# Eight tiles of x turned by DMA transposes instead of TensorE, and twelve loads requested by ScalarE

## The chip, the cores and the metric

The kernel runs on the 8 cores of one Trainium2 chip, one prompt of the batch and 16 of the 128 sample rows on each, with no traffic between the cores. The metric is device microseconds of the slowest core. TensorE does the matrix products and, before the change, all transposes; VectorE, ScalarE and GpSimd work element by element; SyncE only requests DMAs. DMAs are requested by SyncE and ScalarE (the hardware queues) and by GpSimd (the software queue), and 16 DMA engines carry them all out. x is loaded in tiles of 128 tokens by 1024 features, 512 KB each in float32.

## The reference

One layer and a final norm. For x of 2048 tokens by 1024 features on each core (and 16 sample rows):

```
mod = silu(c) @ w_ada + b_ada;  shift, scale, gate = split(mod, 3)
h = rmsnorm(x, norm_gain) * (1 + scale) + shift
z = h @ w_in;  a, ga, u, v, gb, ma, mb = split(z)
ya = pool_mixer(a) * silu(ga)
yb = spatial_gate(u, v) * silu(gb)
merged = sigmoid(ma) * (ya @ w_branch_a) + sigmoid(mb) * (yb @ w_branch_b)
y = rmsnorm(x + gate * (merged @ w_out), final_gain)
```

The products run over features, so h is needed with features on the partitions: 16 tiles of normalised x have to be transposed.

## The kernel before, in words

One list, `order`, holds the stages of the whole kernel; each of the five engines has a program that walks through the list and emits its own part of every stage, with semaphore waits. So the place of a stage in the list sets its place in every engine's stream, and each engine runs its stream in order.

The stages that the change touches come early. For tile t, `("X", t)` is the load of x (requested by SyncE, L1034) and ScalarE's Square with a row sum (L571); `root` is GpSimd's reciprocal root of the mean square (L940, L942), for one tile or a pair; `xn` is VectorE's scaling into a bfloat16 tile (L740). Eight such tiles, `xn[0]` to `xn[7]`, are used in turn. `("T", b)` transposes the four tiles of block b (512 tokens) on TensorE into PSUM (L399; for block 1 in two pairs, L386), and `("E", b)` copies them to `hT` on VectorE (L786; L780 for block 1). hT holds x normalised and turned, 1024 features by 16 + 2048 columns.

`("a", g, b)` multiplies the 512 columns of block b with group g of the `a` weights (L441): 8 products of 128 x 128 by 512 (for block 1 in two halves of 256 columns, for block 0 in two halves of the feature range). Those weights are scaled by 1 + scale first, in stages `("wa", half)`: the float32 weights come in two DMAs of 1 MB (L1042, semaphores d_wa0 and d_wa1), VectorE scales four of their eight slices (L761) and ScalarE the other four (L577). ScalarE also copies each result of `a` out of PSUM (L591).

`("W", name)` is GpSimd's request for a weight (L966 to L969); `shift0`, `shift1` and `v` are requested behind the root of tiles 6 and 7. `("mod", "shift", half)` are TensorE's products with the shift weights (L419), which stand behind the first two groups of `a` of block 3. Behind them come the last two groups, `("R", b)`, which puts scale and shift on hT, and the `v` products (L452, L463), which read hT.

`Waits` leaves out a wait that an engine has already passed. `up` and `at` count semaphore values in a first pass over the same program.

Of the kernel before, what the change touches and what calls it, by code (L numbers as in the profile page):

```python
# [10 lines left out]
T = 2048  # L11
# [12 lines left out]
SAMPLE = 16  # L24
# [23 lines left out]
class Count:  # L48
# [5 lines left out]
    def up(self, sem, key, by=1):  # L54
        self.total[sem] = self.total.get(sem, 0) + by
        self.place[sem, key] = self.total[sem]
        return by

    def at(self, sem, key):
        return self.place.get((sem, key), 1)  # L60
# [25 lines left out]
def emit(count):  # L86
# [38 lines left out]
    def sb(name, shape, dt, at):  # L125
        return nc.alloc_sbuf_tensor_at(name, list(shape), dt, offset=at)


    hT = sb("hT", [128, 8, NCOL], BF16, O_HT)
# [6 lines left out]
    x_in = ([sb(f"xin{t}", [128, D], F32, O_UG + t * 4096) for t in range(4)]  # L136
            + [sb(f"xin{t}", [128, D], F32, O_SGA + (t - 4) * 4096) for t in range(4, 8)]
            + [sb(f"xhi{t}", [128, D], F32, O_XHI + (t - 8) * 4096) for t in range(8, 16)]
            + [sb("xins", [NS, D], F32, O_TEMP + 8192)])
# [4 lines left out]
    for n, name in enumerate(WEIGHTS):  # L144
        at_ = O_RING + (n % N_SLOT) * SLOT
# [44 lines left out]
    xn = [sb(f"xn{i}", [128, D], BF16, (O_TEMP if i < 4 else O_UG) + i % 4 * 2048) for i in range(8)]  # L190
# [39 lines left out]
    def s(name):  # L230
        if name not in S:
            S[name] = nc.alloc_semaphore(name)
        return S[name]

    up, at = count.up, count.at
# [23 lines left out]
    order = [("const", "first"), ("c",), ("W", "scale0"), ("W", "scale1"), ("const", "negh")]  # L259
    for t in (0, 1, 2, 3, SAMPLE):  # L260
        order += [("X", t), ("root", t, t + 1), ("xn", t)]
    order += [("T", 0), ("T", "s"), ("warm", 10, 0), ("E", 0), ("E", "s"), ("mod", "scale", 0), ("mod", "scale", 1), ("wa", 0)]
    order += [("a", g, 0, 0) for g in range(4)] + [("wa", 1)]

    def pair(t):
        return [("root", t, t + 2), ("xn", t), ("xn", t + 1)]
# [2 lines left out]
    order += [("T", 1, 0), ("E", 1, 0)] + pair(6) + [("W", "shift0"), ("W", "shift1"), ("W", "v")]  # L269
    order += [("a", g, 1, 0) for g in range(3)] + [("T", 1, 1), ("E", 1, 1), ("a", 3, 1, 0)]  # L270
    order += [("X", 8), ("X", 9)] + pair(8) + [("X", 10), ("X", 11)] + pair(10) + [("a", 0, 1, 1), ("a", 1, 1, 1)]
    order += [("X", 12), ("a", 2, 1, 1), ("T", 2), ("E", 2), ("X", 13)] + pair(12) + [("a", 3, 1, 1), ("X", 14), ("X", 15)]
    order += pair(14) + [("wa", "s"), ("a", 0, 2), ("a", 1, 2), ("T", 3), ("E", 3), ("a", 2, 2), ("a", 3, 2), ("a", 0, 3), ("a", 1, 3)]
    order += [("mod", "shift", 0), ("mod", "shift", 1), ("R", 0), ("a", 2, 3), ("a", 3, 3), ("R", "s"), ("R", 1), ("a", "s"), ("R", 2), ("R", 3)]
    for b in range(4):
        if b == 3:
# [41 lines left out]
    x_order = [k[1] for k in order if k[0] == "X" and k[1] < SAMPLE]  # L318
    rows = {t: 128 for t in range(16)} | {SAMPLE: NS}
# [6 lines left out]
    def columns(t):  # L326

        return slice(0, NS) if t == SAMPLE else slice(NS + t * 128, NS + (t + 1) * 128)
# [4 lines left out]
    def x_rows(t):  # L333
        return xs if t == SAMPLE else xp[t * 128:(t + 1) * 128, :]

    def pe_program(e):
        pe = Waits(e)
# [30 lines left out]
        for stage, *at_ in order:  # L368
# [8 lines left out]
            elif stage == "T" and at_[0] == 1:  # L377

                pair = at_[1]
                views = [bank(("T", 1, pair, q), "xh", (1, pair, q))[:, :].bitcast(BF16) for q in range(2)]  # L380
                for i in range(2):
                    t = 4 + 2 * pair + i
# [5 lines left out]
            elif stage == "T":  # L388
                b = at_[0]
# [4 lines left out]
                for i in range(4):  # L394
                    t = 4 * b + i
# [35 lines left out]
            elif stage == "a":  # L431
# [4 lines left out]
                r0, r1 = (256 * part[0], 256 * part[0] + 256) if b == 1 else (0, 512)  # L436
                c0 = NS + b * 512
                for k in ks:
                    pe.wait_ge(s("xh"), at("xh", (1, part[0], k // 4) if b == 1 else (b, k // 2)))
                    pe.wait_ge(s("waD" if k % 2 == 0 else "waA"), at("waD" if k % 2 == 0 else "waA", k))  # L440
                    ins = e.matmul(bk[:, r0:r1], slot_of["a"][:, k, g * 128:(g + 1) * 128], hT[:, k, c0 + r0:c0 + r1],  # L441
                                   start=k == 0, stop=k == 7)
# [10 lines left out]
            elif stage == "v":  # L453
                t = at_[0]
# [20 lines left out]
            elif stage == "u":  # L475
                g, p = at_
# [8 lines left out]
            elif stage == "sgu":  # L485
                g, b = at_
# [6 lines left out]
            elif stage == "gb":  # L493
                g, p = at_
                feature_major(("gb", g, p), "gb", g, p, "sgb", (g, p))
            elif stage == "ga":
                g, p = at_
# [40 lines left out]
            elif stage == "out" and at_[0] != "fg":  # L538
                t, hh = at_
# [7 lines left out]
    def act_program(e):  # L547
        act = Waits(e)
# [3 lines left out]
            return bank_of[key]  # L552

        for stage, *at_ in order:
            if stage == "c":
                act.wait_ge(s("d_c"), 16)
                e.activation(cT[:, :, :], cT_f[:, :, :], AF.Silu).then_inc(s("silu_c"), up("silu_c", 0))
            elif stage == "X":
                t = at_[0]
                P = rows[t]  # L560
                act.wait_ge(s(f"d_x{t}"), 16)
                if t < SAMPLE:
                    n = x_order.index(t)
                    out = xn[n % 8]
# [4 lines left out]
                else:  # L569
                    out = xn_s  # L570
# [7 lines left out]
            elif stage == "R" and at_[0] != "s":  # L578
                b = at_[0]
# [6 lines left out]
            elif stage == "a" and at_[0] != "s" and at_[2:] != [0]:  # L586
                g, b = at_[:2]
# [4 lines left out]
            elif stage == "v" and len(at_) == 1:  # L592
                t = at_[0]
# [7 lines left out]
            elif stage == "vn":  # L601
                t = at_[0]
# [4 lines left out]
                out = vn_s[:, :] if t == SAMPLE else vn[:, t, :]  # L607
# [6 lines left out]
            elif stage == "u":  # L614
                g, p = at_
# [4 lines left out]
            elif stage == "gb":  # L620
                g, p = at_
# [6 lines left out]
            elif stage == "ga":  # L628
                g, p = at_
# [29 lines left out]
            elif stage == "out" and at_[0] not in ("rows", "fg"):  # L659
                t, hh = at_  # L660
# [19 lines left out]
            elif stage == "fin":  # L680
                t = at_[0]
# [347 lines left out]
    def sp_program(e):  # L1029
        sp = Waits(e)  # L1030
        for stage, *at_ in order:
            if stage == "X":
                t = at_[0]
                e.dma_start(out=x_in[t][0:rows[t], :], in_=x_rows(t)).then_inc(s(f"d_x{t}"), up(f"d_x{t}", 0, 16))  # L1034
                if t == 0:
                    e.dma_start(out=ident_f[:, :], in_=k_ident).then_inc(s("d_ident"), up("d_ident", 0, 16))
                elif t == 1:
# [21 lines left out]
            elif stage == "vn" and at_[0] >= 15:  # L1059
                t = at_[0]  # L1060
# [33 lines left out]
            elif stage == "fin":  # L1094
                t = at_[0]
                out = yp[t * 128:(t + 1) * 128, :]
# [12 lines left out]
    with nc.Block() as block:  # L1109
        block.tensor(pe_program)  # L1110
        block.scalar(act_program)
        block.vector(dve_program)
        block.gpsimd(pool_program)
        block.sync(sp_program)
# [3 lines left out]
def build():  # L1118
    count = Count()
    emit(count)  # L1120
    count.total = {}
    return emit(count)
# [62 lines left out]
```

## Time and profile before

| what | us |
|---|---|
| median of 3 runs | 435.65 |
| lowest and highest of the runs | 435.01 to 436.04 |
| span of the profiled execution, slowest core (core 0) | 434.0 |
| spans of the eight cores in it | 431.6 to 434.0 |
| TensorE busy, of the span | 401.7 (93%) |
| VectorE, ScalarE, GpSimd busy | 237.7, 181.8, 117.7 |

The span reaches from the first to the last instruction of a core; for the profiled execution no total beside it is printed, and the runs' times contain what lies around the span as well. The mean granted clock of TensorE in the profiled execution is 0.986 to 0.997 on the eight cores. In the rows below, PE is TensorE, PEld its weight load, DVE VectorE, ACT ScalarE, POOL GpSimd, SP SyncE; SPq and ACTq are DMA requests on those engines. Times are microseconds from the span's start unless a column says ns. The granted clock is a share of the full 2.4 GHz.

### The profile page before, as it was taken

To read this page: it belongs to the slowest core of one execution; us is meant where nothing else is said; L and a number is where in the kernel's file an instruction comes from. 1 tells how busy PE (TensorE), PEld (TensorE's weight loads), DVE (VectorE), ACT (ScalarE), POOL (GpSimd) and SP (SyncE) were. 2 spreads that over 40 slices of the span, in tenths; PEclk is the share of its full clock that TensorE was granted. 3 is DMA by queue.
4 is the path that set the end of the run, shared out by engine and by line. 5 is a ranking of instruction groups with operands and counts; after the bars stand their busy time and mean duration, and the time that the engine had idled before them with its cause. 6 is when DMAs were issued, how large, how long until landed. Compare 5 with 4: busy or idle time off the path is not lost.

```text
span 434.0 us, 7360 instructions; the slowest of 8 cores (431.6 to 434.0 us)
## 1 busy us (share of the span) xinstructions
PE 401.7 (93%) x2410; PEld 217.5 (50%) x2424; DVE 237.7 (55%) x409; ACT 181.8 (42%) x323; POOL 117.7 (27%) x157
## 2 busy tenths in 40 slices
PE   0269999999999999999999999999999999999993
PEld 0244745444555665555555555554555555444441
DVE  0252665567788896943232322323327567788885
ACT  0616746887533333333222222221212222577775
POOL 1310640266810962200322212141113232300000
PEclk9997999999999999999999999999999999999998
DMA  8999996759994240093070000069720231397344
GB/s 166 213 294 339 237 166 120 185 67 153 179 157 63 32 69 2 0 138 57 3 102 2 0 2 0 2 87 164 175 111 0 72 124 54 74 302 310 149 164 173
DMA packets 28057, 51.07 MB, mean 118 GB/s; under 512 B 1522, under 2 KB 18290, under 8 KB 28004
## 3 DMA queue, kind: packets, MB, share of 16 engines
q0 software_dynamic: 17744, 18.88, 31.6%
q1 hardware_dynamic: 10132, 31.46, 22.4%
q8 instruction: 20, 0.33, 0.3%
q10 hardware_dynamic: 144, 0.26, 0.2%
q14 instruction: 17, 0.14, 0.1%
HBM read 60.65 MB, written 9.28 MB: 161 GB/s over the span
## 4 chain that ended last, share of the span: by engine, by line
PE 78%; DMA 6%; DVE 5%; POOL 4%; issue 4%; ACT 2%; DVEq 0%; POOLq 0%; ACTq 0%
PE pbk L365 39%; PE pbk L544 11%; PE pbk L516 6%; PE pbk L521 6%; DMA w_scale<-w_ada 6%; PE pbk L463 5%; PE pbk L441 4%; DVE psw L713 2%; PE pbk L528 1%; PE pbk L536 1%; DVE apool L722 1%; PE pbk L503 1%; PE pbk L452 1%; PE pbk L399 1%; POOL psumT L994 1%
## 5 line engine op out<-in xcount | busy, mean ns | idle before, releaser
L1021 POOL TENSOR_TENSOR mergedT<-sma,smb 128x412 bf16<-128x412 bf16 (+1 forms) x40 | 41.9, 1049 | 141.8 <-DVE smb L883 141.8
L880 DVE TENSOR_TENSOR sma<-pbk,sma 128x412 bf16<-128x412 f32 (+1 forms) x40 | 23.5, 588 | 98.3 <-PE pbk L516 97.4
L365 PE MATMUL pbk<-hT,w_ma 128*128 128x412 bf16 (+1 forms) x320 | 62.4, 338 | 0.0
L365 PE MATMUL pbk<-hT,w_mb 128*128 128x412 bf16 (+1 forms) x320 | 62.4, 337 | 0.0
L645 ACT ACTIVATE sma<-pbk 128x412 bf16<-128x412 f32 (+1 forms) x40 | 20.6, 515 | 95.7 <-PE pbk L365 95.5
L544 PE MATMUL pbk<-w_out,mergedT 128*128 128x512 bf16 x250 | 54.9, 379 | 0.3
L365 PEld LDWEIGHTS pbk<-hT,w_ma 128*128 128x128 bf16 x320 | 31.0, 98 | 25.2 <-issue 0.9
L365 PEld LDWEIGHTS pbk<-hT,w_mb 128*128 128x128 bf16 x320 | 31.2, 97 | 24.7
L544 PEld LDWEIGHTS pbk<-w_out,mergedT 128*128 128x128 bf16 x256 | 25.0, 98 | 30.1
L441 PE MATMUL pbk<-hT,w_a 128*128 128x512 bf16 (+1 forms) x156 | 31.8, 356 | 3.1 <-DVE w_a L761 1.6
L516 PE MATMUL pbk<-sga,w_bab 128*128 128x412 bf16 (+1 forms) x160 | 34.5, 337 | 0.0
L521 PE MATMUL pbk<-ug,w_bab 128*128 128x412 bf16 (+1 forms) x160 | 34.4, 338 | 0.0
L647 ACT ACTIVATE smb<-pbk 128x412 bf16<-128x412 f32 (+1 forms) x40 | 20.6, 515 | 31.5 <-PE pbk L365 31.5
L365 PE MATMUL pbk<-hT,w_ga 128*128 128x412 bf16 (+1 forms) x160 | 31.2, 337 | 0.0
L365 PE MATMUL pbk<-hT,w_gb 128*128 128x412 bf16 (+1 forms) x160 | 30.1, 337 | 0.0
L365 PE MATMUL pbk<-hT,w_u 128*128 128x412 bf16 (+1 forms) x160 | 28.8, 337 | 0.0
L399 PE MATMUL pbk<-ident_b,xn 128*128 128x128 bf16 x96 | 8.5, 247 | 20.2 <-DVE xn L740 20.0
L1013 POOL TENSOR_TENSOR ug<-ug,sgb 128x412 bf16<-128x412 bf16 (+1 forms) x20 | 19.8, 1006 | 25.6 <-DVE ug L851 20.0
L463 PE MATMUL pbk<-w_v,hT 128*128 128x512 bf16 (+1 forms) x118 | 26.1, 379 | 0.1
L883 DVE TENSOR_TENSOR smb<-pbk,smb 128x412 bf16<-128x412 f32 (+1 forms) x40 | 23.5, 588 | 4.2
L441 PEld LDWEIGHTS pbk<-hT,w_a 128*128 128x128 bf16 x160 | 15.6, 102 | 17.4 <-issue 8.7
L521 PEld LDWEIGHTS pbk<-ug,w_bab 128*128 128x128 bf16 x160 | 15.6, 98 | 12.3
(155 smaller groups left out, 539.5 us busy)
## 6 DMA issues: line engine op xcount, KB each, us to landing
xin<-xp SPq DMA_DIRECT2D x8, 512.0 KB, 16.1
xhi<-xp SPq DMA_DIRECT2D x8, 512.0 KB, 17.8
w_f<-w_out SPq DMA_DIRECT2D x2, 2048.0 KB, 11.3
xlo<-xp SPq DMA_DIRECT2D x8, 512.0 KB, 9.7
yp<-xhi SPq DMA_DIRECT2D x8, 512.0 KB, 5.8
yp<-xlo SPq DMA_DIRECT2D x7, 512.0 KB, 2.6
w_scale<-w_ada POOLq DMA_DIRECT2D x2, 1024.0 KB, 21.9
wa_f<-w_in SPq DMA_DIRECT2D x2, 1024.0 KB, 25.5
```

The lines of the kernel that those rows point to most:

```text
L365: ins = e.matmul(bk[:, 0:c1 - c0], w[:, k, j * 128:(j + 1) * 128], hT[:, k, c0:c1], start=k == 0, stop=k == 7)
L441: ins = e.matmul(bk[:, r0:r1], slot_of["a"][:, k, g * 128:(g + 1) * 128], hT[:, k, c0 + r0:c0 + r1], start=k == 0, stop=k == 7)
L463: ins = e.matmul(bk[0:P, :], hT[:, k, columns(t)], slot_of["v"][:, k, :], start=k == 0, stop=k == 7)
L516: ins = e.matmul(bk[:, 0:c1 - c0], w[:, 0, c, j * 128:(j + 1) * 128], sga[:, c, c0:c1], start=c == 0, stop=c == 3)
L521: ins = e.matmul(bk[:, 0:c1 - c0], w[:, 1, c, j * 128:(j + 1) * 128], ug[:, c, c0:c1], start=c == 0, stop=c == 3)
L544: ins = e.matmul(bk[:, :], mergedT[:, k, columns(t)], slot_of[f"out{hh}"][:, k, :], start=k == 0, stop=k == 7)
L645: e.activation(sma[n % 3][:, 0:w], bk[:, 0:w], AF.Sigmoid).then_inc(s("sma"), up("sma", (i, p)))
L647: e.activation(smb[n % 3][:, 0:w], bk[:, 0:w], AF.Sigmoid).then_inc(s("smb"), up("smb", (i, p)))
L880: e.tensor_tensor(sma[n % 3][:, 0:w], bk[:, 0:w], sma[n % 3][:, 0:w], ALU.mult).then_inc(s("t1"), up("t1", (i, p)))
L883: e.tensor_tensor(smb[n % 3][:, 0:w], bk[:, 0:w], smb[n % 3][:, 0:w], ALU.mult).then_inc(s("t2"), up("t2", (i, p)))
L1013: e.tensor_tensor(ug[:, g, c0:c1], ug[:, g, c0:c1], sgb[gb_order.index((g, p)) % 3][:, 0:c1 - c0], ALU.mult).then_inc(s("yb"), up("yb", (g ...
L1021: e.tensor_tensor(mergedT[:, i, c0:c1], sma[n][:, 0:c1 - c0], smb[n][:, 0:c1 - c0], ALU.add).then_inc(s("merged"), up("merged", (i, p)))
```

## The change

Block 2 and block 3 (tiles 8 to 15) lose their stages T and E. A new stage `("TD", t)` makes SyncE wait for the normalised tile and request a DMA transpose from `xn` to the tile's 128 columns of hT; the `a` products of these blocks wait for the four transposes of their block. The loads of x tiles 4 to 15 leave SyncE: stages `("load x", 4, 8)` and `("load x", 8, 16)` put them on ScalarE, the first behind the five Squares of tiles 0 to 3 and the sample rows, with a wait for the first half of the `a` weights, the second behind ScalarE's scaling of the second half. SyncE still requests the loads of tiles 0 to 3 and of the sample rows.

```diff
@@ -259,8 +259,9 @@
     for t in (0, 1, 2, 3, SAMPLE):
         order += [("X", t), ("root", t, t + 1), ("xn", t)]
+    order += [("load x", 4, 8)]
     order += [("T", 0), ("T", "s"), ("warm", 10, 0), ("E", 0), ("E", "s"), ("mod", "scale", 0), ("mod", "scale", 1), ("wa", 0)]
-    order += [("a", g, 0, 0) for g in range(4)] + [("wa", 1)]
+    order += [("a", g, 0, 0) for g in range(4)] + [("wa", 1), ("load x", 8, 16)]
@@ -269,8 +270,10 @@
     order += [("X", 8), ("X", 9)] + pair(8) + [("X", 10), ("X", 11)] + pair(10) + [("a", 0, 1, 1), ("a", 1, 1, 1)]
-    order += [("X", 12), ("a", 2, 1, 1), ("T", 2), ("E", 2), ("X", 13)] + pair(12) + [("a", 3, 1, 1), ("X", 14), ("X", 15)]
-    order += pair(14) + [("wa", "s"), ("a", 0, 2), ("a", 1, 2), ("T", 3), ("E", 3), ("a", 2, 2), ("a", 3, 2), ("a", 0, 3), ("a", 1, 3)]
+    order += [("TD", t) for t in (8, 9, 10, 11)]
+    order += [("X", 12), ("a", 2, 1, 1), ("X", 13)] + pair(12) + [("a", 3, 1, 1), ("X", 14), ("X", 15)]
+    order += pair(14) + [("TD", t) for t in (12, 13, 14, 15)] + [("wa", "s")]
+    order += [("a", g, 2) for g in range(4)] + [("a", 0, 3), ("a", 1, 3)]
     order += [("mod", "shift", 0), ("mod", "shift", 1), ("R", 0), ("a", 2, 3), ("a", 3, 3), ("R", "s"), ("R", 1), ("a", "s"), ("R", 2), ("R", 3)]
@@ -436,7 +439,11 @@  (TensorE)
                 for k in ks:
-                    pe.wait_ge(s("xh"), at("xh", (1, part[0], k // 4) if b == 1 else (b, k // 2)))
+                    if b < 2:
+                        pe.wait_ge(s("xh"), at("xh", (1, part[0], k // 4) if b == 1 else (b, k // 2)))
+                    else:
+                        for t in range(4 * b, 4 * b + 4):
+                            pe.wait_ge(s(f"d_xT{t}"), 16)
@@ -552,7 +559,11 @@  (ScalarE)
-            if stage == "c":
+            if stage == "load x":
+                act.wait_ge(s("d_wa0"), 16)
+                for t in range(*at_):
+                    e.dma_start(out=x_in[t][:, :], in_=x_rows(t)).then_inc(s(f"d_x{t}"), up(f"d_x{t}", 0, 16))
+            elif stage == "c":
@@ -1029,9 +1040,14 @@  (SyncE)
-            if stage == "X":
-                t = at_[0]
-                e.dma_start(out=x_in[t][0:rows[t], :], in_=x_rows(t)).then_inc(s(f"d_x{t}"), up(f"d_x{t}", 0, 16))
+            if stage == "TD":
+                t = at_[0]
+                sp.wait_ge(s("xn"), at("xn", t))
+                e.dma_start_transpose(out=hT[:, :, columns(t)], in_=xn[x_order.index(t) % 8][:, :]).then_inc(s(f"d_xT{t}"), up(f"d_xT{t}", 0, 16))
+            elif stage == "X":
+                t = at_[0]
+                if t < 4 or t == SAMPLE:
+                    e.dma_start(out=x_in[t][0:rows[t], :], in_=x_rows(t)).then_inc(s(f"d_x{t}"), up(f"d_x{t}", 0, 16))
```

## Rows read from the trace of the kernel before

**Rows 1.** The page: its first line, and the shares of the chain of waits.

```profile
span 434.0 us, 7360 instructions; the slowest of 8 cores (431.6 to 434.0 us)
PE 78%; DMA 6%; DVE 5%; POOL 4%; issue 4%; ACT 2%; DVEq 0%; POOLq 0%; ACTq 0%
```

**Rows 2.** Groups by line, 41.7 to 73.9 us: count | busy us, mean ns | idle before.

```profile
L786 DVE COPY hT<-pbk 128x1024 bf16<-128x1024 bf16 x8 | 5.0, 684 | 1.7 <-PE pbk L399 1.7
L399 PE MATMUL pbk<-ident_b,xn 128*128 128x128 bf16 x64 | 4.4, 218 | 0.4 <-DVE xn L740 0.2
```

**Rows 3.** Windows: length, busy of PE PEld DVE ACT POOL, PEclk, DMA share, GB/s.

```profile
32.00:34.00 2.00, 1.76 (x5) 0.71 (x6) 0.77 (x3) 0.69 (x2) 0.00 (x0) 0.50 1.01 346
...
41.70:73.90 32.20, 30.34 (x318) 19.81 (x320) 19.07 (x38) 19.78 (x41) 12.43 (x16) 1.00 0.99 185
```

**Rows 4.** Timeline of TensorE: start, length, line, count [idle before <- releaser].

```profile
41.67 1.06 PE L386 MATMUL pbk<-ident_b,xn 128*128 128x128 bf16 x16
43.67 2.94 PE L441 MATMUL pbk<-hT,w_a 128*128 128x256 bf16 x24 [0.94 <-DVE hT L780]
...
53.66 1.04 PE L441 MATMUL pbk<-hT,w_a 128*128 128x256 bf16 x8
...
61.12 7.07 PE L441 MATMUL pbk<-hT,w_a 128*128 128x512 bf16 x31
68.02 1.77 PE L419 MATMUL pbk<-cT,w_shift 128*128 128x17 bf16 x64
```

**Rows 5.** Timeline of SyncE's DMA requests, early and late.

```profile
5.71 1.75 SPq L1042 DMA_DIRECT2D wa_f<-w_in  x2
...
25.23 8.93 SPq L1034 DMA_DIRECT2D xhi<-xp  x8
...
374.90 5.38 SPq L1093 DMA_DIRECT2D xlo<-xp  x8
```

**Rows 6.** Timeline of ScalarE, 431 to 434: the only DMA on its queue.

```profile
431.19 0.37 ACTq L690 DMA_DIRECT2D yp<-xlo  x1
```

**Rows 7.** DMA requests of 5.72 to 6.3 us: count, KB, us to landing.

```profile
wa_f<-w_in SPq DMA_DIRECT2D x1, 1024.0 KB, 24.3
```

**Rows 8.** Timeline of ScalarE: weight copies, first and last part of two Squares.

```profile
33.31 1.33 ACT L577 ACTIVATE w_a<-wa_f,s 128x512 bf16<-128x512 f32 x2 [1.34 <-DMA wa_f<-w_in]
35.59 1.06 ACT L571 ACTIVATE xn<-xin 128x1024 bf16<-128x1024 f32 x1 [0.94 <-DMA xin<-xp]
...
37.75 0.19 ACT L571 ACTIVATION_READ_ACCUMULATOR xn<-xin 128x1 f32 x1
```

**Rows 9.** Timeline of VectorE: normalised tiles 4 and 5, 8 to 11, 14 and 15.

```profile
39.25 1.42 DVE L740 TENSOR_SCALAR xn<-xin,rr 128x1024 bf16<-128x1024 f32 x2 [5.03 <-POOL rr L942]
...
50.09 2.98 DVE L740 TENSOR_SCALAR xn<-xhi,rr 128x1024 bf16<-128x1024 f32 x4 [1.07 <-POOL rr L942]
...
59.11 1.42 DVE L740 TENSOR_SCALAR xn<-xhi,rr 128x1024 bf16<-128x1024 f32 x2 [1.37 <-POOL rr L942]
```

**Rows 10.** DMA of the whole span: a queue (packets, MB, share of 16 engines); requests.

```profile
q1 hardware_dynamic: 10132, 31.46, 22.4%
...
stg_sw<-swt_l SPq DMA_DIRECT2D x1, 256.0 KB, 2.6
stg_pw<-pw_l SPq DMA_DIRECT2D x1, 256.0 KB, 4.7
...
yp<-xlo SPq DMA_DIRECT2D x1, 256.0 KB, 2.2
```

**Rows 11.** Timeline of SyncE: the requests of two of these loads.

```profile
71.62 0.33 SPq L1047 DMA_DIRECT2D stg_sw<-swt_l  x1
...
72.46 0.43 SPq L1049 DMA_DIRECT2D stg_pw<-pw_l  x1
```

**Rows 12.** GpSimd: both requests of shift weights, and the second's time to landing.

```profile
44.99 2.37 POOL L969 DMA_DIRECT2D w_shift<-w_ada  x2
...
w_shift<-w_ada POOLq DMA_DIRECT2D x1, 1024.0 KB, 18.6
```

## Prediction

> **What bounds the kernel now.** I read the chain of waits first: 78% of the span is TensorE [rows 1], so a stretch counts where TensorE is late. The change lies in the stretch 41.7 to 73.9 us, where the rows of x tiles 4 to 15 are turned and multiplied with the `a` weights. TensorE is busy there for 30.34 of 32.20 us at full clock, while the DMA engines show a share of 0.99 and move only 185 GB/s [rows 3]. So TensorE is the bound by itself, with 1.9 us of idle time, and everything behind (shift, `v`, and so on) follows it in the written order: a microsecond gained or lost here should reach the end.
>
> **What is removed.** 64 transposes (4.4 us of TensorE) and 8 copies out of PSUM (5.0 us of VectorE) [rows 2]. If the turned tiles were there at no cost, the 4.4 us would come off TensorE; VectorE's time lies beside TensorE.
>
> **Part 1: ScalarE requests twelve loads.** Before, SyncE had asked for all of them by 34.2 us (25.23 + 8.93) [rows 5], with nobody behind it. ScalarE is in order, so what is behind the requests waits.
> First group: it waits for the first half of the `a` weights, which lands at 5.71 + 24.3 = 30.0 us [rows 5, 7]. Price of a request: 0.37 us from the one DMA of ScalarE's queue [rows 6]; 0.67 from eight x loads late in the kernel (5.38 / 8, from 374.90); 1.12 from eight under load (8.93 / 8) [rows 5]. I take 0.67. Four cost 2.7 us, to 32.7. Behind them stand ScalarE's scaled copies of weights for TensorE's first products, but X4 below is later still, so this costs nothing of its own.
> The second half of the weights (1 MB) now shares the engines with these loads, which were queued behind it before. It landed just ahead of 33.31 [rows 8]. At between its full rate (1 MB in 3.2 us) and half of it, it lands between 33.2 and 36.3; I take 36.3. Two copies follow (1.33 us [rows 8]): 37.7. Then come the second eight requests: 8 x 0.67 = 5.4 us (bounds 3.0 and 8.9), to 43.1. Tiles 4 to 7 have landed by then.
> Now ScalarE squares tiles 4 and 5, in 2.35 us as before (35.59 to 37.94) [rows 8]: 45.5, against 37.94, or 7.5 late. The normalised tile 5 was ready at 39.25 + 1.42 = 40.67 [rows 9], but TensorE took it only at 41.67 [rows 4]: 1.0 us of that is slack. Its transposes and copies take the same 2.0 us to 43.67 [rows 4]; 7.5 - 1.0 = 6.5, less half a microsecond for the first tile of the two, which TensorE can turn while it waits for the second: the `a` products of block 1 start 6.0 us late. Tiles 8 to 11 follow in the same queues; as ScalarE's waits for TensorE shrink on the way, I carry 6.0 on for them too: normalised tile 8 moves from 50.84 to 56.8 and tile 11 from 53.07 to 59.1 (the first and last of four instructions of 0.75 us [rows 9]).
>
> **Part 2: the transposes on the DMA engines.** No row shows such a transfer, so it is bounded. One tile is 128 x 1024 x 2 B = 262 KB. Low: at the 346 GB/s that plain loads reach between 32 and 34 us [rows 3], 0.76 us. High: if its pieces of 128 elements (128 rows by 8 blocks of hT: 1024 of 256 B, 64 to an engine) cost as much as this trace's packets, 0.224 x 434.0 x 16 / 10132 = 0.153 us each on SyncE's queue [rows 10], that is 9.8 us. Between them: two 256 KB loads on the same queue land at 71.62 + 2.6 = 74.2 and 72.46 + 4.7 = 77.2, 3.0 us apart (a small load lies between) [rows 10, 11]. I take 2.0 us for a tile, midway between the low end and these loads, and keep 0.76 and 9.8. Behind the last byte comes a landing time: a 256 KB store alone took 2.2 us, less 0.76 for its bytes: 1.5 us, rounded up [rows 10].
> SyncE asks one after another: tile 8 at 56.8, so tile 11 is in hT at 56.8 + 4 x 2.0 + 1.5 = 66.3, tile 15 at 56.8 + 8 x 2.0 + 1.5 = 74.3. (Tile 15 itself is normalised by 64.3: it came 5.8 us behind the end of block 1's products, 60.53 against 54.70 [rows 4, 9], and these now end at 54.7 - 2.2 + 6.0 = 58.5, as half of the 4.4 us of transposes lay among them and is gone.)
> TensorE's `a` products of block 2 take 6.9 us (32 at 0.216, from 61.12 to 68.02 [rows 4]): 66.3 to 73.2. Block 3 waits for tile 15: 74.3. Before it began at 61.12 + 6.90 / 2 = 64.6. Loss: 9.7 us.
>
> The Trainium skill has two rules on Part 2 that disagree. Its page DMA: Bandwidth & Descriptors (Latency and other measured facts) gives DMA transposes an effective 261 GB/s: an estimate of 1.0 us for a tile, and 440.3 us by the sum here. Its page VectorE: DVE Perf Modes (The three transpose paths) gives 1309 ns for 128 x 128 by DMA against 390 ns on TensorE: eight blocks one after another would be an estimate of 10.5 us for a tile, and 513 us. No run here shows either yet; the first stands beside rival (a) below, the second beside (b), which are worked out from rows.
>
> **What hides.** Behind block 3 come the `shift` products, whose weights must have landed. GpSimd requests them (from 44.99 to 47.36) after tile 7's root, so 6.0 later, and they landed 18.6 us behind [rows 12]: at about 72, with up to 6 us more if the transposes' 2 MB go ahead of them. They are needed at 74.3 + 3.5 = 77.8, so it is covered, barely at the worst. If TensorE's clock falls while it waits from 58.5 to 66.3, as it stood at 0.50, 1.2 GHz, between 32 and 34 us [rows 3], block 2 takes some 3 us more (6 us of it at half speed), of which block 3's wait for tile 15 hides 1.1; I count nothing and keep 1.9 for the range.
>
> **Sum.** The profiled execution has a span of 434.0 us [rows 1]; the median of the runs, 435.65, lies 1.65 above it (launch and end, not changed). 434.0 + 9.7 + 1.65 = 445.4 us.
>
> **Rivals.**
> (a) Short transposes; the late x tiles alone decide. At 0.76 us for a tile, tile 11 is there at 59.1 + 0.76 + 1.5 = 61.4, block 2 ends at 68.3, tile 15 is there before: loss 3.7, 439.3 us. For: the plain loads' rate. Against: the DMA share of 0.99 over the stretch. From 1.7 us a tile down, block 2's products end later than tile 15 lands; I count tiles under 1.2 us here.
> (b) Transposes as dear as packets of their own. At 9.8 us, tile 15 lands at 56.8 + 78.4 + 1.5 = 136.7: loss 72, 508 us. At 4.5 us a tile it is 94.3, loss 29.7, 465.4. I count tiles over 3.5 us here. For: the engines are already at a share of 0.99 with 185 GB/s, so small pieces cost time, not bytes. Against: 0.153 us is a packet's time with others in flight, and of 31.46 MB / 10132 = 3.1 KB each.
> (c) Not slower. Requests at 0.37 us, the second half of the weights not delayed (33.2), 0.76 for a tile: X4 is 2.0 late (34.6 + 8 x 0.37 = 37.6, against 35.59 [rows 8]), block 1 with its slack 1.0 late, ending at 53.5; tile 11 in hT at 53.07 + 2.0 + 0.76 + 1.5 = 57.3; block 2 ends at 64.2, against 64.6: 0.4 gained, 435.3 us, no change that can be told. With requests at nothing, tile 11 is there at 55.3, block 2 ends at 62.2: 2.4 gained, 433.2. It decides from where TensorE's 4.4 us outweigh the late tiles: requests under 0.4 us and tiles under 0.8 at once. Against it: all three ends must be the low ones together.
>
> **How the numbers follow.** Forecast (a tile at 1.2 to 3.5 us; 441.1 to 457.4 with part 1 as taken): 0.51. (a): 0.20. (b): 0.15. (c): 0.14, of which 0.07 faster by over 0.2%, 0.05 within 0.2% (about what a measurement here can tell from no change), 0.02 just slower. So faster 0.07, same 0.05, slower 0.51 + 0.20 + 0.15 + 0.02 = 0.88. Range: from 436.5, which takes in (a) with cheaper requests and leaves out (c), to 466, which takes in (b) up to 4.5 us a tile; outside is (c) and about half of (b), some 0.2.
>
> **What will show it.** The first Square of tile 4 on ScalarE near 43 us, behind the eight requests (right), or at 36 to 38 (c). The duration of SyncE's eight transposes and their landings: 2 us apart (forecast), under 1.7 (a), over 4 (b). TensorE's first idle time in front of a block 2 product, ended by a DMA into hT, and a second in front of block 3. The shift product near 78 us, against 68.02. It would be wrong if the requests did not hold ScalarE, or if TensorE waited for shift or `v` weights that the transposes had pushed back.

## The result, and the profile after

The changed kernel takes 457.25 us (median of 4 runs, 456.65 to 457.82), the kernel before 435.51 us beside it: a ratio of 1.0501, interval 1.0485 to 1.0517, or 21.7 us slower. The forecast of 445.4 us had the sign and the place, and less than half of the size. The profiled execution has a span of 455.5 us on its slowest core (core 7); the others lie between 452.4 and 455.5, so all eight cores lose about the same. In the experiments below, times leave out single runs in which one die ran 20 to 76 us longer at a lower granted clock.

Four lines of the page of the kernel after: the span, the shares of the chain that ended last, the clock in 40 slices, and the packets.

```profile
span 455.5 us, 7242 instructions; the slowest of 8 cores (452.4 to 455.5 us)
...
PEclk9988955899999999999999999999999999999999
...
DMA packets 36504, 53.15 MB, mean 117 GB/s; under 512 B 9970, under 2 KB 26738, under 8 KB 36452
...
PE 74%; DMA 7%; DVE 4%; ACT 3%; issue 3%; POOL 3%; SPq 3%; ACTq 1%; DVEq 0%; POOLq 0%
```

Before, TensorE had 78% of the chain and DMA 6% [rows 1]; now it is 74% and 7%, and SyncE's requests, which were not in the chain, have 3% (SPq). The packets under 512 B rose from 1522 on the page before to 9970. That is 8448 more, or 1056 for each of eight tiles: the 1024 pieces of 256 B that the prediction counted for a tile, and little else. In the clock's row the two 5s and the 8 behind them (slices of 11.4 us, from 57 us on) are new; before, a 9 stood there.

TensorE's timeline of the kernel after, to be laid beside [rows 4]:

```profile
45.22 2.94 PE L448 MATMUL pbk<-hT,w_a 128*128 128x256 bf16 x24 [0.95 <-DVE hT L791]
48.88 4.92 PE L448 MATMUL pbk<-hT,w_a 128*128 128x256 bf16 x40
76.81 13.08 PE L448 MATMUL pbk<-hT,w_a 128*128 128x512 bf16 x48 [23.00 <-DMA hT<-xn]
89.73 1.77 PE L422 MATMUL pbk<-cT,w_shift 128*128 128x17 bf16 x64
```

Block 1's products begin at 45.22 (before 43.67), block 2's at 76.81 behind 23.00 us of waiting for a DMA into hT, and the shift products at 89.73. Before, these stood at 68.02: 21.71 us late here, and 21.74 us late at the end. So the whole loss lies ahead of the shift products, and the rest of the program passes it on unchanged.

What the DMA did meanwhile: SyncE's timeline shows when each transpose was requested and for how long the request held SyncE (start, length; the seventh, which is like the eighth, is left out).

```profile
51.88 2.06 SPq L1046 DMA_TRANSPOSE hT<-xn  x1
54.04 6.88 SPq L1046 DMA_TRANSPOSE hT<-xn  x1
61.02 7.54 SPq L1046 DMA_TRANSPOSE hT<-xn  x1
68.64 4.79 SPq L1046 DMA_TRANSPOSE hT<-xn  x1
73.52 1.98 SPq L1046 DMA_TRANSPOSE hT<-xn  x1
75.59 1.23 SPq L1046 DMA_TRANSPOSE hT<-xn  x1
...
78.27 1.25 SPq L1046 DMA_TRANSPOSE hT<-xn  x1
```

There are two prices for one and the same request: around 7 us for the second and third, and 1.25 us for the last three, with the steps between them at the start (the first has nothing ahead of it on SyncE's queue) and from 68 to 75 us. The view of all eight (requests in ns, then from request to landing in us, each min/median/max):

```profile
L1046 SPq DMA_TRANSPOSE hT<-xn x8: 1232/2021/7541, 51.9 to 78.3; - x8
...
DMA to landing us min/median/max: 3.1/6.0/18.6
```

By the DMA records the eight tiles landed at 65.16, 72.62, 75.78, 76.67, 77.56, 78.86, 80.13 and 81.33 us. GpSimd's `shift` and `v` weights, requested from 45.95 to 49.81 (two requests of 1 MB and two of 0.5 MB), landed at 61.28, 68.87, 72.20 and 75.09. The transposes became cheap as these ended. The packets by queue say why (q0 is GpSimd's software queue, q1 SyncE's; columns: packets, MB, share of the engines' time; packets overlap in time, so that shares can add up to more than 100%). The kernel after from 58 to 72 us:

```profile
DMA packets 4103, 2.57 MB, mean 183 GB/s; under 512 B 2100, under 2 KB 4102, under 8 KB 4102
...
q0 software_dynamic: 2050, 2.05, 91.9%
q1 hardware_dynamic: 2052, 0.51, 31.1%
```

The same from 76 to 78 us, with the weights through:

```profile
DMA packets 1994, 0.50 MB, mean 249 GB/s; under 512 B 1994, under 2 KB 1994, under 8 KB 1994
...
q1 hardware_dynamic: 1994, 0.50, 120.0%
```

In the first stretch there are 2050 packets of weights, of 1 KB each, and 2052 pieces of the transposes, one for one. That is 147 pieces in a microsecond, so 1024 take 1024 / 147 = 7.0 us, which is what a request then cost. In the second, q1 is alone: 1994 pieces in 2 us, or 1.03 us for 1024 of them. The Trainium skill, page DMA: Bandwidth & Descriptors (Queues, rings and completion order), says that each DMA engine takes turns between the queue rows that have work, packet by packet; the trace agrees, with 2050 against 2052. So until the weights are through, only as many pieces pass as packets of weights.

Three windows of the kernel after give TensorE's clock (length; busy time of PE, PEld, DVE, ACT, POOL; PEclk; DMA share; GB/s):

```profile
53.80:76.80 23.00, 0.01 (x1) 0.03 (x1) 3.04 (x5) 4.07 (x8) 5.48 (x6) 0.59 1.23 186
...
80.00:82.00 2.00, 2.00 (x6) 0.72 (x5) 0.00 (x0) 0.60 (x1) 0.00 (x0) 0.50 0.57 91
82.00:84.00 2.00, 2.00 (x11) 0.91 (x10) 0.00 (x0) 0.60 (x1) 0.00 (x0) 0.99 0.91 215
```

While TensorE waits the granted clock falls, and it still stands at 0.50 (1.2 GHz) with the engine fully busy at 80 to 82: 6 products in 2 us there, 11 in the 2 us behind. The 48 products therefore took 13.08 us and not 48 x 0.216 = 10.4.

### The profile page after: what moved, and what is told of

Its sections match the earlier page's. It is cut to its first block, busy times and chain, and to the rows that moved or that the text cites. A ratio compares the mean times of both kernels' runs of the same rounds, so it can differ in the third digit from the quotient of the medians.

```text
span 455.5 us, 7242 instructions; the slowest of 8 cores (452.4 to 455.5 us)
## 1 busy us (share of the span) xinstructions
PE 401.0 (88%) x2360; PEld 214.4 (47%) x2360; DVE 232.3 (51%) x401; ACT 181.6 (40%) x323; POOL 116.9 (26%) x157
## 4 chain that ended last, share of the span: by engine, by line
PE 74%; DMA 7%; DVE 4%; ACT 3%; issue 3%; POOL 3%; SPq 3%; ACTq 1%; DVEq 0%; POOLq 0%
PE pbk L368 37%; PE pbk L551 11%; PE pbk L523 6%; PE pbk L528 6%; DMA wa_f<-w_in 5%; PE pbk L448 5%; PE pbk L470 5%; DMA hT<-xn 2%; SPq L1046 2%; DVE psw L724 2%; ACTq L565 1%; ACT xn L582 1%; PE pbk L535 1%; PE pbk L543 1%; DVE apool L733 1%
## 5 line engine op out<-in xcount | busy, mean ns | idle before, releaser
L448 PE MATMUL pbk<-hT,w_a 128*128 128x512 bf16 (+1 forms) x160 | 33.8, 371 | 26.0 <-DMA hT<-xn 23.0
L1015 POOL TENSOR_TENSOR rstd<-rstd,negh 128x1 f32<-128x1 f32 (+1 forms) x17 | 9.8, 574 | 46.3 <-DVE rstd L838 46.2
```

## The experiments

In the expectations P is the theory that a transpose's pieces take turns with whatever else the DMA engines have in hand, so that GpSimd's weights set the price. S is that the first transposes are slow by themselves, whatever runs beside them. L is that the late x tiles, requested by ScalarE, are what costs. All ratios are to the kernel before on the same chip (medians of 435.9 to 436.7 us).

**Weights behind the transposes (e1_weights_after).** `shift` and `v` weights are requested only when all eight transposes have landed:

```diff
-    ... + pair(6) + [("W", "shift0"), ("W", "shift1"), ("W", "v")]
+    ... + pair(6)
-    order += pair(14) + [("TD", t) for t in (12, 13, 14, 15)] + [("wa", "s")]
+    order += pair(14) + [("TD", t) for t in (12, 13, 14, 15)] + [("W", "shift0"), ("W", "shift1"), ("W", "v")] + [("wa", "s")]
...
+                if name == "shift0":
+                    for t in range(8, 16):
+                        pool.wait_ge(s(f"d_xT{t}"), 16)
```

> The changed kernel, but GpSimd asks for the shift and v weights only once all eight transposes have landed. Theory P (turns: pieces of the transposes and packets of the weights on the software queue take turns one for one on the DMA engines, so a tile costs 6.9 us while weights are under way and 1.25 us without): the eight transposes land about 1.3 us apart, tile 11 at about 57 us instead of 76.7, block 2 starts there instead of at 76.8; then the shift weights are late (asked for at about 64, landed at 80 to 83), so the shift products stand near 82 instead of 89.7 and the kernel takes about 449 us. Rival S (start-up: the first transposes of a stream are slow whatever runs beside them): the first four take 13, 7, 7 and 5 us again, tile 11 lands at about 76, the weights are asked for at 81, and the kernel takes 465 us or more.

454.97 us, ratio 1.042 (1.040 to 1.044). The view of its transposes (min/median/max of the requests in ns, then from request to landing in us):

```profile
L1049 SPq DMA_TRANSPOSE hT<-xn x8: 1216/1278/2493, 52.4 to 63.8; - x8
...
DMA to landing us min/median/max: 3.1/3.6/4.7
```

Its TensorE timeline:

```profile
60.50 12.71 PE L448 MATMUL pbk<-hT,w_a 128*128 128x512 bf16 x48 [5.52 <-DMA hT<-xn]
...
79.27 1.00 PE L422 MATMUL pbk<-cT,w_shift 128*128 128x17 bf16 x32 [6.06 <-DMA w_shift<-w_ada]
87.00 1.00 PE L422 MATMUL pbk<-cT,w_shift 128*128 128x17 bf16 x32 [6.73 <-DMA w_shift<-w_ada]
```

With the weights out of the way a request holds SyncE for 1.28 us (median), every tile lands within 4.7 us, and block 2 begins at 60.50 in place of 76.81. S falls: the first four transposes are as quick as the last. The loss falls only from 21.7 to 18.5 us (454.97 - 436.49), since the weights are now what is late: the shift products wait 6.06 and 6.73 us for them and end at 88.00, where the changed kernel's end at 91.50. In these waits the clock falls once more (0.50 from 80 to 87 us), and the 16 `a` products behind take 5.78 us in place of 3.61. My figure for the time was too low, as the second half of the `shift` weights landed at 86.87, some 4 us later than the latest that I had counted with.

**Loads back on SyncE (e2_loads_sp).** The twelve x loads are requested by SyncE, ahead of the transposes; the rest is the changed kernel:

```diff
-            if stage == "load x":
-                act.wait_ge(s("d_wa0"), 16)
...
+            if stage == "load x":       # in SyncE's program
+                for t in range(*at_):
+                    e.dma_start(out=x_in[t][:, :], in_=x_rows(t)).then_inc(s(f"d_x{t}"), up(f"d_x{t}", 0, 16))
```

> The changed kernel with the twelve x loads back on SyncE, ahead of the transposes. Theory P: the loads are not what costs; block 1 is back at 43.7 us and the weights are asked for 1 us earlier, but tile 11 still lands when the weights are through, at 74 to 76: 455 to 457 us. Rival L (the requests on ScalarE cost the 6.0 us that the prediction gave them): about 451 us.

456.84 us, ratio 1.0472 (1.0451 to 1.0492), the time of the whole change. TensorE's timeline:

```profile
43.70 2.94 PE L448 MATMUL pbk<-hT,w_a 128*128 128x256 bf16 x24 [0.94 <-DVE hT L787]
...
76.82 12.52 PE L448 MATMUL pbk<-hT,w_a 128*128 128x512 bf16 x47 [24.40 <-DMA hT<-xn]
```

Block 1 is back at 43.70, its place before the change, and block 2 begins at 76.82 all the same. What ScalarE's requests cost is paid inside the wait for the transposes, and L falls.

**Only the loads (e3_act_loads_only).** The kernel before, its twelve loads requested by ScalarE:

```diff
+    order += [("load x", 4, 8)]
...
+    order += [("a", g, 0, 0) for g in range(4)] + [("wa", 1), ("load x", 8, 16)]
...
+                if t < 4 or t == SAMPLE:
                     e.dma_start(out=x_in[t][0:rows[t], :], in_=x_rows(t)).then_inc(s(f"d_x{t}"), up(f"d_x{t}", 0, 16))
```

> The kernel before with the twelve x loads requested by ScalarE, and no transpose on the DMA engines. Theory P: tile 4's Square at 38.6 instead of 35.6 us, block 1's products 1.5 us late: 437 us. Rival L: 6.0 us late, 441.5 us.

438.30 us, ratio 1.0038 (1.0023 to 1.0053): 1.8 us. Its Square of tile 4 on ScalarE, and block 1:

```profile
39.73 1.06 ACT L576 ACTIVATE xn<-xin 128x1024 bf16<-128x1024 f32 x1 [3.74 <-issue]
...
46.34 2.94 PE L442 MATMUL pbk<-hT,w_a 128*128 128x256 bf16 x24 [0.94 <-DVE hT L785]
```

The Square is 4.1 us late (before 35.59 [rows 8]), block 1 on this core 2.7, the end 1.8. This is the price of part 1 by itself, between the two expectations.

**Weights ahead of the transposes (e5_weights_early).** As e2, and GpSimd asks for the weights at 40.6, once x tile 7 has landed:

```diff
+    order += ... + pair(4) + [("W", "shift0"), ("W", "shift1"), ("W", "v")] + ...
-    ... + pair(6) + [("W", "shift0"), ("W", "shift1"), ("W", "v")]
+    ... + pair(6)
...
+                if name == "shift0":
+                    pool.wait_ge(s("d_x7"), 16)
```

> The changed kernel with the x loads on SyncE, and the shift and v weights asked for at 39 us, as soon as x tile 7 has landed, instead of at 45 us. Theory P: the weights now take turns with the loads of tiles 8 to 15 and are through by about 64 us, so the last transposes are short (1.3 us) and the first ones long; tile 15 of x lands at 55 to 62; tile 11 in hT at 62 to 66: 440 us, between 434 and 446. Rival S: the first transposes are as long as before, tile 11 at 74 to 76: 455 us.

456.88 us, ratio 1.0462 (1.0446 to 1.0477), a miss by 17 us. The queues from 46 to 56 us (q1 has the x loads):

```profile
q0 software_dynamic: 738, 0.76, 61.2%
q1 hardware_dynamic: 520, 1.43, 55.2%
```

TensorE's timeline:

```profile
76.22 12.45 PE L448 MATMUL pbk<-hT,w_a 128*128 128x512 bf16 x48 [24.11 <-DMA hT<-xn]
```

I had counted on the weights moving at a good rate from 41 us. Their first packet is recorded at 45.39, 4.8 us behind the request, and beside the x loads GpSimd's queue got 0.76 MB in 10 us, or 76 GB/s. Here too the queues go packet for packet: from 46 to 52 us q0 moved 318 packets and q1 312, but 0.33 MB against 1.14, as a packet of the loads is the larger one. The weights landed at 61.06, 67.96, 71.79 and 74.69, as in the changed kernel, though asked for 5 us earlier; and the transposes met them again.

**Loads beside the transposes (e7_loads_beside).** e1, and ScalarE asks for six x tiles a second time (3 MB that nothing reads) as the transposes begin, so that the company of the transposes is of another queue and of larger packets:

```diff
+            elif stage == "TD" and at_[0] == 8:      # in ScalarE's program
+                act.wait_ge(s("xn"), at("xn", 7))
+                act.wait_ge(s("xx"), at("xx", 11))
+                for t in range(2, 8):
+                    e.dma_start(out=x_in[t][:, :], in_=x_rows(t)).then_inc(s("d_again"), up("d_again", t, 16))
```

> The kernel of e1_weights_after with six more x loads (tiles 2 to 7 again, 3 MB, not used) requested by ScalarE behind the Squares of tiles 8 to 11, so that plain loads of a hardware queue, and not the software queue's weights, run beside the first transposes. Theory P in its wide form (any queue's packets take turns with the pieces): a piece waits for a packet of 4 KB (0.16 to 0.2 us), the loads have 48 packets on each of the 16 engines, so the first transpose lands some 9 us later than in e1, at about 66 instead of 56.8 us, tile 11 at about 69 instead of 60.4; the transposes behind the loads' end are 1.3 us each. In its narrow form (only the software queue): 57 to 58 and 60 to 62 us.

469.2 us in one execution. The view of its transposes:

```profile
L1054 SPq DMA_TRANSPOSE hT<-xn x8: 1263/2445/11327, 51.5 to 78.9; - x8
...
DMA to landing us min/median/max: 4.1/7.5/22.0
```

Its DMA from 56 to 68 us (the GB/s are 40 slices of 0.3 us; q10 is ScalarE's queue):

```profile
GB/s 288 324 15 70 124 70 0 15 29 15 0 15 29 29 71 356 260 438 315 433 102 74 150 146 103 133 133 103 130 247 379 349 260 382 413 381 281 382 410 367
...
q10 hardware_dynamic: 549, 2.03, 91.2%
q1 hardware_dynamic: 1279, 0.32, 17.0%
```

The transposes are slow again, with no weights in flight: it need not be GpSimd's queue that is beside them; ScalarE's does it too. It is worse than turns alone would make it. From 56.6 to 60.2 us little moves on either queue (0 to 124 GB/s), and a request held SyncE for up to 11.3 us. Turns do not explain a standstill, nor do the packets go one for one here (549 against 1279), and the cores differ widely (tile 11 landed between 69.0 and 77.3). That is left open.

**Only the `v` weights behind (e8_v_after).** The `shift` weights stay where they were, `v` is asked for behind the transposes, with e1's wait at `v`:

```diff
-    ... + pair(6) + [("W", "shift0"), ("W", "shift1"), ("W", "v")]
+    ... + pair(6) + [("W", "shift0"), ("W", "shift1")]
...
+                if name == "v":
+                    for t in range(8, 16):
+                        pool.wait_ge(s(f"d_xT{t}"), 16)
```

> The changed kernel with the v weights alone asked for behind the transposes; the shift weights stay where they were. Theory P: half of the packets are gone, so the transposes are short from where the shift weights are through, about 63 to 66 us; tile 11 lands at about 67 instead of 76.7, block 2 starts 10 us earlier; the v weights (asked for at 72) land at about 86, when they are needed: 447 to 449 us. If the transposes' own start were slow: tile 11 at 75, and 457 us or more.

453.65 us, ratio 1.0389 (1.0366 to 1.0411). TensorE's timeline:

```profile
72.53 13.42 PE L448 MATMUL pbk<-hT,w_a 128*128 128x512 bf16 x48 [18.40 <-DMA hT<-xn]
85.79 1.76 PE L422 MATMUL pbk<-cT,w_shift 128*128 128x17 bf16 x64
```

With a third of the weights gone (1 of 3 MB; the expectation took it for half), block 2 begins 4.3 us earlier (72.53), and the shift products 3.9 us earlier. The direction is P's and the size is not: I had the `shift` weights through at 63 to 66, and they landed at 63.55 and 70.34. The pieces slow the weights too, though far less than the weights slow the pieces: GpSimd's queue moved 2278 packets in 14 us alone (54 to 68 us in the kernel before) and 2050 beside the pieces (58 to 72 in the kernel after). What else made the second half late in e8 is not shown.

**Half of the transposes (e9_block3_only).** Tiles 8 to 11 go back to TensorE and VectorE; only 12 to 15 go by DMA:

```diff
-    order += [("TD", t) for t in (8, 9, 10, 11)]
-    order += [("X", 12), ("a", 2, 1, 1), ("X", 13)] + ...
+    order += [("X", 12), ("a", 2, 1, 1), ("T", 2), ("E", 2), ("X", 13)] + ...
...
-                    if b < 2:
+                    if b < 3:
```

> The changed kernel with block 2 turned on TensorE and VectorE as before, and only tiles 12 to 15 by DMA transposes. Theory P: the four transposes start at 58 to 62, get 157 pieces per us while the weights last (to about 74), so two and a half are done then and the rest take 1 us each: tile 15 in hT at about 77, block 3 starts there, 12 us later than in the kernel before, with some 2 us lost to the clock: 449 to 451 us. If a transpose cost the 2.0 us of the prediction: tile 15 at 68, 441 us.

452.10 us, ratio 1.0356 (1.0338 to 1.0373), 1 to 3 us above what was expected. The view of its four transposes:

```profile
L1045 SPq DMA_TRANSPOSE hT<-xn x4: 1563/4636/6848, 58.8 to 73.6; - x4
```

TensorE's timeline:

```profile
79.20 5.59 PE L447 MATMUL pbk<-hT,w_a 128*128 128x512 bf16 x16 [15.23 <-DMA hT<-xn]
```

Half of the transposes cost seven tenths of the loss (452.10 - 436.65 = 15.5 of 21.7 us). The four were requested from 58.8 on and landed at 72.6, 77.0, 78.1 and 79.1: how many there are matters little, as the wait ends soon after the weights do. The last weights landed at 76.42 here and block 3 began at 79.20; in the changed kernel they landed at 75.09 and block 2 began at 76.81.

**Keeping TensorE busy (e10_warm, e11_warm_long).** Products that nothing reads are put ahead of block 2, 95 and then 122 of them, so that the clock should not fall during the wait:

```diff
-    order += [("a", g, 2) for g in range(4)] + [("a", 0, 3), ("a", 1, 3)]
+    order += [("warm", 122, 1)] + [("a", g, 2) for g in range(4)] + [("a", 0, 3), ("a", 1, 3)]
```

> The changed kernel with 95 products that nobody reads (20.5 us at full clock) on TensorE in front of block 2, so that it doesn't stand idle while it waits for the transposes. The wait is the same; block 2 and 3 then run at full clock and take 10.4 us instead of 13.1: 454.6 us. If the low clock costs nothing on the path: 457.3 us.

> As e10_warm, with 122 products (26.4 us) instead of 95, so that they end when the transposes of block 2 have landed and TensorE has no idle time in front of block 2 in which its clock falls. If the low clock is what costs on the path: block 2 and 3 run at a granted clock of 1.00 and take 10.4 us instead of 13.1, the products that nobody reads end at about 80.5, which is 4 us behind the landing of tile 11 in the changed kernel: 458 to 459 us. If keeping TensorE at work makes the weights land later, as it seemed in e10: shift weights on the slowest core at 70 to 72 instead of 66 to 69, 461 us.

e10: 460.62 us, ratio 1.0548 (1.0530 to 1.0567), and no answer: on that chip tile 11 landed only at 80.1, 5 us behind the last of the 95 products, and the clock fell in that gap; it stood at 0.50 from 80 to 82 us. TensorE's timeline:

```profile
80.22 2.29 PE L448 MATMUL pbk<-hT,w_a 128*128 128x512 bf16 x5 [5.14 <-DMA hT<-xn]
```

e11: 459.81 us, ratio 1.0549 (1.0532 to 1.0565), with the clock high throughout. Its TensorE timeline:

```profile
54.84 26.50 PE L408 MATMUL pbk<-w_scale,ident_b 128*128 128x512 bf16 x122
81.17 10.52 PE L448 MATMUL pbk<-hT,w_a 128*128 128x512 bf16 x48
```

Its granted clock is 1.00 from 82 to 84 us and 0.988 to 0.993 over the span on all cores, where the changed kernel has 0.959 to 0.969. The same 48 products take 10.52 us in place of 13.08: the low clock costs 2.6 us of the loss. (The two timelines are of two chips; on the chip of e11 the changed kernel's 48 take 12.81, which makes it 2.3.) Nothing is won by it here, as the 122 products run until 81.17, past the end of the wait.

**The change once more (after_again).** The changed kernel unchanged, beside e11:

> The changed kernel once more, for comparison on the same chip as e11_warm_long. 457.3 us, a ratio to the kernel before of 1.050. If this chip is the slower one for the weights, as e10 seemed to show: 459 us or more.

458.97 us, ratio 1.0526 (1.0503 to 1.0548). The same kernel thus lies 1.7 us apart on two chips. Differences of 2 us between experiments on different chips, as between e1 and e8, decide nothing. The weights are later on this chip with or without the products of e11: the second half of the `shift` weights landed at 70.17 here and at 70.44 in e11, so that keeping TensorE at work is not what delays them.

## Why the prediction was right and wrong

- **"I take 2.0 us for a tile": this step failed.** Tile 11 was to be in hT at 66.3, 9.5 us behind the first request at 56.8. It landed at 76.67, 24.8 us behind the first request at 51.88. The term was 15.3 us too small. One price for all eight was the fault: while weights are under way a tile costs about 7 us, and alone it costs 1.25 (e1: 1.28). A part of the 24.8 that had no term at all is the 4.5 us from the first request to the first piece (56.34; 1.3 us in e1). For the second and third tile rival (b) had it, that small pieces cost time and not bytes; the last three are close to the price of rival (a). The row that could have decided it was there: the DMA share of 0.99 at 185 GB/s [rows 3], and GpSimd's weights, which land 18.6 us behind their request [rows 12]. I used the weights only as something that the transposes might push back, and did not ask what the weights do to the transposes.
- **The two rules of the Trainium skill.** The 261 GB/s of its page DMA: Bandwidth & Descriptors (Latency and other measured facts), given there for a non-contiguous middle dimension, agree with the quiet stretch (249 GB/s from 76 to 78 us) and not with 58 to 72, where the pieces moved 0.51 MB in 14 us, 37 GB/s. The 1309 ns for 128 x 128 of its page VectorE: DVE Perf Modes (The three transpose paths) are not what a block costs inside one request: eight blocks are 1.25 us apart from the next eight.
- **Part 1, 6.0 us late at block 1: mis-sized, 1.55.** The second half of the `a` weights was not delayed (landed at 32.46, forecast 36.3). The eight requests began at 33.09, not 37.7, and ran beside ScalarE's copies instead of behind them, as its timeline in the kernel after shows:

```profile
32.88 0.72 ACT L588 ACTIVATE w_a<-wa_f,s 128x512 bf16<-128x512 f32 x1 [12.36 <-issue]
33.09 0.46 ACTq L565 DMA_DIRECT2D xhi<-xp  x1
...
34.73 0.71 ACT L588 ACTIVATE w_a<-wa_f,s 128x512 bf16<-128x512 f32 x1
35.04 3.41 ACTq L565 DMA_DIRECT2D xhi<-xp  x5
38.60 1.06 ACT L582 ACTIVATE xn<-xin 128x1024 bf16<-128x1024 f32 x1 [3.17 <-issue]
```

  The eight took 33.09 to 38.45, 5.36 us, against 5.4 forecast, and the Square does stand behind them (38.60, before 35.59: 3.0 late). Less the 1.0 of slack and the half microsecond of the first tile, as in the prediction, that makes 1.5, and 1.55 came. So only the start of the eight was wrong. In the sum part 1 is worth nothing, as e2 shows; alone it costs 1.8 us (e3).
- **"I count nothing" for the clock: mis-sized, 2.3 to 2.6 us** (e11). The 3 us that the prediction gave it before hiding were near, and the 1.9 that it kept for the range too low: block 3 had no wait of its own left that could hide any of it, since tile 15 (81.33) was there before block 2's products ended. That TensorE stood idle for 23 us and not 8 is not what made it dear: behind 5.52 us of idle time in e1 the 48 products took 12.71 us, 2.3 over the 10.4 at full clock.
- **The path held.** TensorE waits on a DMA into hT ahead of block 2, and what it loses there reaches the end: 21.71 us at the shift products, 21.74 at the end. The wait for `shift` weights did not come, for these landed at 68.87.
- **The terms together.** The shift products were forecast at 77.8 and came at 89.73, 11.9 us later: 15.3 for the transposes, less 4.9 since the first was requested earlier than forecast (51.88, not 56.8), less 1.1 for block 3's wait that is gone, and 2.5 for the clock (rounded).
- **What was luck.** That 457.25 lies within the stated range, and at the end of the sum's span for tiles of 1.2 to 3.5 us, is luck: no tile cost 3.5 us, and the loss was one wait ahead of block 2 and not two.

No version tried beats the kernel before. The DMA engines are full where the transposes come to run [rows 3]; with the weights asked for well ahead of the transposes, shortly before them or behind them, the sum of what has to pass comes out late somewhere ahead of the shift products (e5, the change, e1). TensorE's 4.4 us [rows 2] were the cheaper price.

## What to carry to other kernels

A DMA transpose is to be priced by the number of its pieces and by what else the DMA engines have in hand just then, not by its bytes: the same tile cost 1.25 us alone and 7 us in company. Before a transpose is moved from TensorE to the DMA engines, read the DMA share of the stretch in which it would run, and if that is near one, ask which transfer will take turns with it and who waits for that transfer. Work put on an engine that is already full is not off the path, even where the engine relieved is the one that bounds the kernel.

## What was unexpected of the hardware

- A small piece takes a turn as a large packet does: 2052 pieces of 256 B against 2050 packets of 1 KB from 58 to 72 us. So do packets of 1 KB and the larger ones of the x loads (318 against 312 in e5).
- The requests hold the engine that issues them, up to 7.54 us on SyncE here and 11.3 us in e7. Nothing urgent may stand behind them on that engine.
- The first transpose was requested at 51.88, and from 52 to 55 us this is what moved in the kernel after (q10 has the x loads):

```profile
DMA packets 413, 0.65 MB, mean 217 GB/s; under 512 B 17, under 2 KB 337, under 8 KB 412
...
q0 software_dynamic: 320, 0.33, 77.9%
q10 hardware_dynamic: 92, 0.31, 32.3%
```

  There is no line for q1. Its first piece is recorded at 56.34, 4.5 us behind the request and behind the last x tile (55.11). In e1, with x loads and no weights in flight, the first piece came 1.3 us behind the request, and q1 moved 998 packets from 52 to 56. In e9, with weights in flight and the last x tile landed (56.81), it came 4.4 us behind (58.81 to 63.19). So the delay goes with GpSimd's weights and not with the x loads. By what it comes about stays open, like the standstill in e7.
- Beside the x loads GpSimd's queue got 76 GB/s (e5, 46 to 56 us). With only the pieces beside it, it got 2.05 MB in 14 us, 146 GB/s, and alone 2.28 MB (54 to 68 us in the kernel before), 163 GB/s.
